# Two unrolled pairs on TensorE and pre-turned inputs in a hybrid attention, recurrence and mixture-of-experts kernel

## The diff under test

On TensorE alone, pairs 1 and 2 of the expert stage are written out in the program ahead of the loop, which then starts at pair 3; the other engines keep their loops from 1. A turned copy of `x`, turned copies of both layers' `p` and one array of parameter columns are laid out in HBM ahead of the launch, so the kernel's transposes of them, and the copies of the parameters out of PSUM, are gone. The turned `x` comes in four transfers of 256 KB, two ahead of the first weight unit and two behind it; `x` itself now lands after both units of `k0`. The waiting matmuls at the start (`keep_warm`) go from 14 to 20.

```diff
             pe.wait_ge(consts, 5)
-            pe.wait_ge(mix_landed, 16)
-            pe.transpose(bank(7, 0, 2 * KD), rows_in[0:2 * KD, :], ident[0:2 * KD, 0:2 * KD]).then_inc(prm_psum, 1)
-            pe.wait_ge(x_in, 16)
-            pe.wait_ge(x_in1, 16)
-            turn(res, lambda half: None, range(4), xT_psum)
...
-            keep_warm(6, 14)
+            keep_warm(6, 20)
-            def turn_rows():
-                pe.wait_ge(prm_ready, 1)
-                pe.wait_ge(rows_landed, 16 * 8)
-                pe.transpose(bank(7, 0, N_ROWS), rows_in[0:N_ROWS, :], ident[0:N_ROWS, 0:N_ROWS]).then_inc(prm_psum, 1)
...
-            attn_project(unit_of["k0"], (4, 5), fresh=normed(0), between={(0, 1): turn_rows})
+            attn_project(unit_of["k0"], (4, 5), fresh=normed(0))
...
-            turn_embedding(0, 0)
...
                     if p == WIDE - 1:
                         gather(it + 1)
-                        turn_embedding(1, turned_banks[1])
...
             full_item(0, first=True)
             half_item(0)
+            for pair in range(1, E // 2 - 1):
+                full_item(pair)
+                half_item(pair)
             pe.wait_ge(items_ready, 2)
             more = pe.value_load(ctl[0:1, ITEMS:ITEMS + 1], min_val=0, max_val=EXTRA // 2)
             pairs = pe.snap(more + E // 2)
-            with pe.Fori(1, pairs) as pair:
+            with pe.Fori(E // 2 - 1, pairs) as pair:
                 full_item(pair)
                 half_item(pair)
```

The transfers at the start, on SyncE and ScalarE:

```diff
+            def load_turned(k):
+                sp.dma_start(x_in_turned[:, 2 * k:2 * k + 2, :], x_turned[:, 2 * k:2 * k + 2, :]).then_inc(turned_in[k], 16)
+            for k in range(2):
+                load_turned(k)
+            load_unit(0, 0, dense_w[0])
+            for k in range(2, 4):
+                load_turned(k)
+            load_unit(0, 1, dense_w[1])
             for t in range(TB):
-                sp.dma_start(res[:, t, :], x[0, t * P:(t + 1) * P, :]).then_inc((x_in, x_in1)[t], 16)
-            load_dense(dense[0])
-            (eight transfers of parameter rows)
+                sp.dma_start(res[:, t, :], x[0, t * P:(t + 1) * P, :]).then_inc(x_in, 16)
...
-            act.dma_start(rows_in[0:2 * KD, :], ln_mix.rearrange("l (k p) -> (l k) p", p=P)).then_inc(mix_landed, 16)
-            act.wait_ge(prm_ready, 1)
-            norm_hi(0, MIX, range(4))
+            act.dma_start(prm[:], columns).then_inc(columns_landed, 16)
...
+            act.wait_ge(columns_landed, 16)
+            def first_hi(half):
+                for k in range(4 * half, 4 * half + 4):
+                    if k % 2 == 0:
+                        act.wait_ge(turned_in[k // 2], 16)
+                    a = act.activation(xh[:, k, :], x_in_turned[:, k, :], ACT.Copy, scale=col(MIX, k))
+                    if k % 2:
+                        a.then_inc(xh_ready, 1)
+            first_hi(0)
             split_dense(1)
-            act.wait_ge(x_in, 16)
-            act.wait_ge(x_in1, 16)
+            first_hi(1)
+            split_dense(2)
+            act.wait_ge(x_in, 32)
             squares(lambda t: region[:, 512 + D * t:512 + D * (t + 1)])
```

More of the change, by code:

```diff
@@ L150, in expert_units, with build @@
     return out
-def build(nc, x, p, ln_mix, ln_ffn, ln_ple, ln_final, attn_lambda_q1, attn_lambda_k1,
-          attn_lambda_q2, attn_lambda_k2, attn_subln, lru_conv_w, lru_conv_b, lru_gate_a_b,
-          lru_gate_x_b, lru_lambda, moe_w_router, dense_w, expert_w, rope, out):
+def build(nc, x, ln_final, attn_lambda_q1, attn_lambda_k1, attn_lambda_q2, attn_lambda_k2, moe_w_router,
+          rope, dense_w, expert_w, columns, x_turned, p_turned, out):
     slot_of, unit_of = {}, {}
@@ L196, in build @@
     scatter_banks = (2, 6, 3, 7)
-    gate_banks, embedding_banks, turned_banks = [(4, 5, 6, 7), (2, 3, 6, 7)], [((0, 1), (2, 3)), ((0, 1), (4, 5))], (0, 2)
+    gate_banks, embedding_banks = [(4, 5, 6, 7), (2, 3, 6, 7)], [((0, 1), (2, 3)), ((0, 1), (4, 5))]
     tiles = [(qb, h0, nh) for half in (0, 4) for qb, h0, nh in ((0, half, 4), (1, half, 2), (1, half + 2, 2))]
@@ L278, in build @@
         wT = [region[:, TB * D:TB * D + BANK], xn[:, 1, BANK:2 * BANK]]
-        rows_in = region[:, 256:256 + P]
+        x_in_turned = raw[:, SLOTS - 1, 0:KD * SEQ].rearrange("p (k t) -> p k t", k=KD)
         lam_in = region[0:1, 0:4 * HD].rearrange("p (i n) -> p i n", i=4)
@@ L286, in build @@
         hTl = region_r[:, 1024:2048].rearrange("p (k t) -> p k t", k=4)
-        p_in = [region[:, c:c + TB * DP].rearrange("p (t n) -> p t n", t=TB) for c in (1024, 1280)]
+        p_in = [region[:, c:c + KP * SEQ].rearrange("p (k t) -> p k t", k=KP) for c in (1024, 1280)]
         sig = region[:, 0:TB * BANK].rearrange("p (t n) -> p t n", t=TB)
@@ L327, in build @@
         hi_done, lo_done, unit_used = sem("hi_done"), sem("lo_done"), sem("unit_used")
-        x_in, x_in1, mix_landed, rows_landed, rope_in, lam_landed, rw_in, p_landed, lnf_in, stored = map(sem, (
-            "x_in", "x_in1", "mix_landed", "rows_landed", "rope_in", "lam_landed", "rw_in", "p_landed", "lnf_in", "stored"))
+        x_in, columns_landed, rope_in, lam_landed, rw_in, p_landed, lnf_in, stored = map(sem, (
+            "x_in", "columns_landed", "rope_in", "lam_landed", "rw_in", "p_landed", "lnf_in", "stored"))
         zeroed, consts, tri_ready = sem("zeroed"), sem("consts"), sem("tri_ready")
-        prm_psum, prm_ready = sem("prm_psum"), sem("prm_ready")
+        turned_in = [sem(f"turned_in{k}") for k in range(KD // 2)]
         lam_summed, lam_exp, lam_ready, lam_psum, nlam_ready = map(sem, (
@@ L349, in build @@
             "silu_done", "hid_ready", "hT_psum", "hTh_ready", "hTl_ready"))
-        pT_psum, pTh_ready, pTl_ready, gate_ready = map(sem, (
-            "pT_psum", "pTh_ready", "pTl_ready", "gate_ready"))
+        pTh_ready, pTl_ready, gate_ready = map(sem, (
+            "pTh_ready", "pTl_ready", "gate_ready"))
         xp_zero, xp_ready, conv_ready, scan_in, uh_ready, ul_ready = map(sem, (
@@ L406, in load_item @@
                         load_unit(s, half, expert_w[one, u].rearrange("e p n -> p (e n)"))
-            for t in range(TB):
-                sp.dma_start(res[:, t, :], x[0, t * P:(t + 1) * P, :]).then_inc((x_in, x_in1)[t], 16)
-            load_dense(dense[0])
[L412 to L422, removed]
+            def load_turned(k):
[6 more added lines that the diff above has]
+            load_unit(0, 1, dense_w[1])
+            for t in range(TB):
+                sp.dma_start(res[:, t, :], x[0, t * P:(t + 1) * P, :]).then_inc(x_in, 16)
             sp.dma_start(rope_sb, rope.rearrange("(t p) a f -> p t a f", p=P)).then_inc(rope_in, 16)
@@ L619, in transposed_project @@
                     mm.then_inc(unit_used, 1)
[L621 to L626, removed]
             def tokens(a, t):
@@ L720, in times_values @@
                 mm.then_inc(pv_done, 1)
-            attn_project(unit_of["k0"], (4, 5), fresh=normed(0), between={(0, 1): turn_rows})
+            attn_project(unit_of["k0"], (4, 5), fresh=normed(0))
             attn_project(unit_of["q0"], (6, 7), between={(1, 0): lambda: rot_transposes(0, (4, 5))})
             attn_project(unit_of["v0"], (0, 1), between={(1, 0): lambda: rot_transposes(1, (6, 7))})
-            pe.wait_ge(prm_ready, 2)
             pe.wait_ge(lam_ready, 1)
@@ L1091, in norm_hi @@
                     if k % 2 == 0:
-                        act.wait_ge(xT_psum, 4 * n + k // 2 + 1)
+                        act.wait_ge(xT_psum, 4 * n + k // 2 - 3)
                     a = act.activation(xh[:, k, :], ps[:, banks[k // 2], (k % 2) * SEQ:(k % 2 + 1) * SEQ], ACT.Copy,
@@ L1096, in norm_hi @@
                         a.then_inc(xh_ready, 1)
-            act.dma_start(rows_in[0:2 * KD, :], ln_mix.rearrange("l (k p) -> (l k) p", p=P)).then_inc(mix_landed, 16)
-            act.wait_ge(prm_ready, 1)
-            norm_hi(0, MIX, range(4))
+            act.dma_start(prm[:], columns).then_inc(columns_landed, 16)
+            act.wait_ge(consts, 5)
+            act.activation(ident_r, ident[:], ACT.Copy).then_inc(turners_ready, 1)
+            act.activation(mask_r[:, P:2 * P], mask[:], ACT.Copy).then_inc(turners_ready, 1)
+            act.activation(mask_r[:, 0:P], mask[:], ACT.Copy, scale=0.0).then_inc(turners_ready, 1)
+            act.wait_ge(columns_landed, 16)
[7 more added lines that the diff above has]
+            first_hi(0)
             split_dense(1)
-            act.wait_ge(x_in, 16)
-            act.wait_ge(x_in1, 16)
+            first_hi(1)
+            split_dense(2)
+            act.wait_ge(x_in, 32)
             squares(lambda t: region[:, 512 + D * t:512 + D * (t + 1)])
@@ L1182, in o_hi @@
                                    scale=gsub[:, 0:1]).then_inc(oh_ready, 1)
[L1184 to L1187, removed]
             split_dense(used("q0") + 1)
@@ L1226, in _ @@
             o_hi(2)
```

(48 more changed lines are left out.)

## The program it belongs to

```python
def reference(x, p, ln_mix, ln_ffn, ...):
    h = x
    for i in range(DEPTH):
        hn = rmsnorm(h, ln_mix[i])
        if i % 2 == 0:
            h = h + diff_attention(hn, ...)
            h = h + swiglu(rmsnorm(h, ln_ffn[i]), ffn_w_gate[j], ffn_w_up[j], ffn_w_down[j])
        else:
            h = h + recurrent_block(hn, ...)
            h = h + moe_swiglu(rmsnorm(h, ln_ffn[i]), moe_w_router[j], moe_w_gate[j], moe_w_up[j], moe_w_down[j])
        h = h + per_layer_embedding(h, p[i], ln_ple[i], ple_w_proj[i], ple_w_gate[i])
    return rmsnorm(h, ln_final)

def per_layer_embedding(h, p_i, ln_g, w_proj, w_gate):
    g = jax.nn.sigmoid(rmsnorm(h, ln_g) @ w_gate)
    return g * (p_i @ w_proj)
```

## Baseline

| | us |
|---|---|
| median of three runs | 1374.61 |
| lowest and highest | 1371.12, 1375.93 |
| the profiled execution, its own time | 1374.81 |
| its span in the trace | 1373.1 |
| PE busy | 1319.0 (96%) |
| DVE busy | 785.0 (57%) |
| ACT busy | 687.2 (50%) |

### Profiler output for the unedited kernel

One profiled execution on the slowest core, in us unless ns is written; L12 is line 12 of the kernel. 1 busy time (PEld: TensorE's weight loads), 2 busy tenths in 40 slices (PEclk: granted clock), 3 DMA queues, 4 the chain that ended last, 5 costly groups with the idle time before them and its releaser, 6 DMA issues.

```text
span 1373.1 us, 17444 instructions
## 1 busy us (share of the span) xinstructions
PE 1319.0 (96%) x6568; PEld 959.9 (70%) x6568; DVE 785.0 (57%) x785; ACT 687.2 (50%) x769; POOL 16.0 (1%) x23
## 2 busy tenths in 40 slices
PE   8998999999999889999999999989999989999997
PEld 7776788888899678873468873458884457885355
DVE  5565555445678788871178861158881048882026
ACT  5465643333769577740167750157760046771035
POOL 2100000000000000000000000000000000000000
PEclk9998999999999999999999999999999999999999
DMA  9510954343345479989999999999999999999990
GB/s 378 209 62 1 386 201 186 123 148 144 138 185 204 164 279 363 366 337 422 421 421 421 420 417 417 419 421 421 422 421 371 421 421 421 421 421 372 421 379 31
DMA packets 61175, 432.34 MB, mean 315 GB/s; under 512 B 7201, under 2 KB 7826, under 8 KB 8994
## 3 DMA queue, kind: packets, MB, share of 16 engines
q1 hardware_dynamic: 60210, 430.09, 77.0%
q10 hardware_dynamic: 720, 1.06, 0.2%
q0 software_dynamic: 160, 0.03, 0.0%
HBM read 430.11 MB, written 1.05 MB: 314 GB/s over the span
## 4 chain that ended last, share of the span: by engine, by line
PE 83%; DVE 5%; ACT 4%; DMA 4%; issue 3%; SPq 0%; DVEq 0%; ACTq 0%
PE ps L529 19%; PE ps L519 18%; PE ps L521 18%; PE ps L979 13%; PE ps L991 5%; DMA raw<-in_expert_w 3%; PE ps L885 2%; PE ps L903 1%; DVE w_lo L1593 1%; PE ps L949 1%; PE ps L688 1%; PE ps L609 1%; DVE xl L1598 1%; PE ps L611 1%; ACT w_hi L1062 1%
## 5 line engine op out<-in xcount | busy, mean ns | idle before, releaser
L1593 DVE TENSOR_TENSOR w_lo<-raw,w_hi 128x2048 fp32r<-128x2048 f32 x169 | 380.2, 2287 | 61.7 <-ACT w_hi L1073 44.6
L1073 ACT ACTIVATE w_hi<-raw 128x2048 fp32r<-128x2048 f32 x171 | 325.7, 1917 | 90.5 <-PE ps L529 88.6
L519 PE MATMUL ps<-w_hi,xh 128*128 128x512 f32 (+1 forms) x864 | 338.3, 393 | 14.2 <-DVE xl L1598 6.7
L521 PE MATMUL ps<-w_hi,xl 128*128 128x512 f32 (+1 forms) x864 | 335.1, 389 | 0.0
L529 PE MATMUL ps<-w_lo,xh 128*128 128x512 f32 (+1 forms) x864 | 225.1, 391 | 3.4 <-DVE w_lo L1593 2.5
L519 PEld LDWEIGHTS ps<-w_hi,xh 128*128 128x128 f32 x864 | 164.3, 190 | 51.1 <-issue 18.6
L1582 DVE TENSOR_TENSOR w_lo<-raw,w_hi 128x2048 fp32r<-128x2048 f32 (+1 forms) x68 | 154.8, 2279 | 73.7 <-PE ps L529 52.4
L979 PE MATMUL ps<-raw,w_hi_p 128*64 128x512 f32 (+1 forms) x1024 | 196.8, 541 | 0.0
L529 PEld LDWEIGHTS ps<-w_lo,xh 128*128 128x128 f32 x864 | 159.1, 189 | 44.0 <-DVE w_lo L1593 9.2
L521 PEld LDWEIGHTS ps<-w_hi,xl 128*128 128x128 f32 x864 | 164.2, 190 | 32.3
L1062 ACT ACTIVATE w_hi<-raw 128x2048 fp32r<-128x2048 f32 (+1 forms) x68 | 128.5, 1898 | 70.8 <-PE ps L529 63.8
(11 more groups left out here) (307 smaller groups left out, 1021.9 us busy)
## 6 DMA issues: line engine op xcount, KB each, us to landing
raw<-in_expert_w SPq DMA_DIRECT2D x336, 1024.0 KB, 14.6
raw<-in_dense_w SPq DMA_DIRECT2D x71, 1024.0 KB, 7.2
res<-in_x SPq DMA_DIRECT2D x2, 512.0 KB, 4.6
raw<-in_dense_w SPq DMA_DIRECT2D x2, 512.0 KB, 3.8
out<-xn SPq DMA_DIRECT2D x4, 256.0 KB, 2.5
region<-in_p ACTq DMA_DIRECT2D x2, 256.0 KB, 7.0
region<-in_ln_final ACTq DMA_DIRECT2D x1, 512.0 KB, 3.7
xn<-in_rope SPq DMA_DIRECT2D x1, 96.0 KB, 6.9
```

Of the source, the lines that this page charges most:

```text
L519: pe.matmul(b, a_hi[:, k, t * P:(t + 1) * P], hi(u, off, w), start=(first and k == 0), stop=False, skip_group_check=True)
L521: pe.matmul(b, a_lo[:, k, t * P:(t + 1) * P], hi(u, off, w), start=False, stop=False, skip_group_check=True)
L1073: act.activation(w_hi[:, (U0 + u) % HI_RING, :], raw[:, s, off:off + UNIT], ACT.Copy).then_inc(hi_done, 1)
L1593: dve.tensor_tensor(w_lo[:, (U0 + u) % LO_RING, :], raw[:, s, off:off + UNIT], w_hi[:, (U0 + u) % HI_RING, :].bitcast(F32), ALU.subtract). ...
```

## On the chip

About level: a run takes 0.31% less time than it did.

| | before | after |
|---|---|---|
| median, us | 1374.55 | 1368.61 |
| lowest and highest | 1371.12, 1377.19 | 1367.83, 1370.36 |
| the profiled execution, its own time | 1374.81 | 1369.09 |
| its span | 1373.1 | 1367.3 |

Each median is of six runs. The ratio of after to before is 0.9969, with a 95% interval of 0.9957 to 0.9980: faster by 0.2 to 0.4%. The medians lie 5.9 us apart and the ratio says 4.3 us. The prediction was 1359.4 us, 15.2 us faster, with a range of 1353 to 1366 us: the kernel ended above that range, and less than half of the gain came. In the later rounds one execution of the kernel before (4694.3 us) and one of the kernel with the start alone (7120.8 us) ran several times as long, and the ratios leave them out.

A forecast was written before the change was run, and what follows sets the result against it. TensorE was taken to bound both places changed, with DMA close behind in the expert stage. Start 4.9 + back edges 8.8 + transposes 2.0 - DMA 0.5 = 15.2 us, so 1359.4 us, range 1353 to 1366.

The forecast's parts named there:

- 0.5 us off for the weights' transfers: Expert stage: DMA must follow TensorE; its slack lets most of the gain through, so only 0.5 us is subtracted.
- one stretch of 20 us with 3.7 us in it: Expert stage at 1020 us: DMA ran at 343 GB/s over 20 us, 3.7 us of slack, because the ring was full.
- similar smaller gaps elsewhere: DMA pauses outside the stretch at 1020 us, expected to let most of the gain through; no size given for them.
- 2 x 4.4 = 8.8 us, both back edges vanish: Expert stage: two of three pair boundaries are TensorE back edges, 18.93 us against 14.50 at loop entry; both vanish, 8.8 us.
- the first unit arrives at 7 us, is split at 9 us, and all moves 4.9 us forward: Kernel start: about 1.5 MB suffices, half of turned x and one unit, so projections begin 4.9 us earlier than 13.83 us.
- dropping four transposes in five places: TensorE: the dropped short transposes of p, and those of the rows, give about 2 us.
- The rival: Written-out pairs: fetching longer TensorE code costs, say, 5 us a pair beyond the gain, ending about 1380 us; chance of slower 0.03.

The follow-up runs named there:

- the kernel with the start alone: The changed kernel with TensorE's loop back at pair 1, so only start, parameters and embeddings are changed: 1369.25 us, ratio 0.9975 to the kernel before.

## Looking back

### Why the prediction was wrong

**The main cause.** The prediction took 0.5 us off for the weights' transfers (the stream of weights), as pauses in them would let most of the gain through. That was the step that failed: the stream took about half of what TensorE gained or more, 6.4 us by the medians. In the kernel before, a pair of items took 214.3 us on TensorE's loop, with about 5 us in the back edge. A pair has 84 units of 1.049 MB, 88.1 MB, which at the 421 GB/s of the trace take 209.2 us. With the stream made lighter by an eighth, a pair of the changed kernel took 209.07 us. TensorE's need without the back edge and the stream's need are the same to 0.2 us, so there was no room left for the stream's own stops. And it does stop: an item's 42 units need 104.6 us at 421 GB/s. From residual addition to residual addition the full item took TensorE 132.4 us, so there the ring of 14 fills up, and near its end the transfers pause (393 GB/s over 10 us around 825 and 1035 us, 333 around 1245 us). The half item took 78 to 80 us, so it uses units faster than they arrive and has run the ring empty at the end of each pair. The pairs therefore took 210.5 and 212.2 us, with ScalarE waiting 1.02 and 2.69 us for a unit at their ends, and behind the loop a first weight unit that came late cost TensorE an idle stretch of 2.13 us. Two pairs of kernels show it with a number: the whole change gave 12.3 us by the medians when the expert units were made an eighth lighter (1372.32 to 1359.98 us), and with full units 5.9 us by the medians, 4.3 us by the ratio. So even with the stream out of the way some 3 us of the forecast 15.2 were missing by the medians (0.7 us by the profiled executions, 1374.00 and 1359.55 us). The start, below, was 1.7 us short in the traces; how much of the rest is spread between executions stays open.

The profile before held the figures. Over the whole stage the stream was short of 421 GB/s by 11.9 us, and the prediction looked at one stretch of 20 us with 3.7 us in it and took "similar smaller gaps elsewhere" as enough for 15 us. What had to be compared was the time of a pair, 214.3 us, with its bytes at the ceiling, 209.2 us, and then where in the pair the stream stands still and where TensorE runs out: a gap in the full item doesn't serve a wait at the end of the half item unless the ring is deep enough to carry it there. The page "Perfetto Trace Analysis" of the Trainium skill (section Roofline, on HBM use above 100%) puts the ceiling of a lone core at its 16 DMA engines, about 435 GB/s in all; the trace agrees to 3%, with 421 GB/s at a DMA share of 1.01.

**The back edges.** The step "2 x 4.4 = 8.8 us, both back edges vanish" was right in its mechanism. The idle time of TensorE there (3.19 and 3.11 us) and the matmuls at the lower clock behind it are gone at both boundaries. With the light stream, the kernel with the pairs written out gained 5.3 and 5.2 us from pair to pair, which is some 4.8 us for a boundary and 0.46 us for the transposes of `p`. With the full stream 3.8 and 2.0 us were left. The page "Runtime: NRT & Kernel Launch" of the Trainium skill (Instruction fetch mechanics) says that a taken branch whose target isn't in the current window forces a fetch before execution goes on; the 3.1 to 3.3 us of idle time at each back edge, and none at the entrance of the loop when no unit was late, agree with it, but no run here separates the fetch from the rest of the branch.

**The start.** The step "the first unit arrives at 7 us, is split at 9 us, and all moves 4.9 us forward" was too optimistic: the changed kernel's profile shows 3.2 us behind attention. Two things were off. ScalarE could begin the split at 8.59 us and not 7. The prediction counted 1.5 MB, half of the turned `x` and one unit, and that many bytes had indeed been moved in time, 1.57 MB by 7.0 us. But the unit was complete only some 1.5 us later, and by 8.5 us 2.10 MB had been moved, where half of `x`, the unit and the parameter columns make 1.63: so some 0.5 MB of the transfers issued behind the unit came before its last bytes. And TensorE, idle for 2.21 us in wait for it, ran part of the first unit at half the clock, 1.20 GHz for 2.40, from 12.1 to 15.1 us, at some 0.43 us a matmul for 0.23. That cost 1.6 us: 3.28 us of lead at the first matmul had become 1.6 us by its `w_lo` products (15.92 for 17.55 us). With 12 more waiting matmuls the clock stayed at 1.00. Then something that nobody had forecast gave 1.3 us back. Between 103 and 108 us the kernel before runs at the lower clock (0.90 and 0.75 over 100 to 105 and 105 to 110 us), and the changed kernel doesn't: its lead was 1.9 us at the first matmul behind a wait near 100 us (100.97 for 102.82) and 3.2 us behind attention. All three profiled kernels with the old start have this stretch and none of the five with the new start; why is open. With the new start and the loop as before, the trace had the unit 0.2 us earlier, no clock drop, and 5.0 us of lead. So the traces give 3 to 5 us for this start, depending on where the clock falls, and 1.3 us or more of either figure is the clock stretch near 105 us, which is luck and not the mechanism of the prediction.

**The transposes.** About 2 us were expected from dropping four transposes in five places. The half item of pair 0 took 77.15 us without them and 77.61 with them when the stream was light: 0.46 us each, 2.3 us for five, so the size was about right for TensorE. With the full stream the same half item took 77.90 us after the change and 77.58 before, so in the expert stage this gain, too, went to the stream.

**The loop's end.** The prediction had nothing there, and 2.9 us were lost. With TensorE's loop taken away altogether the way from the last half item's first residual addition to the one behind the loop was 72.62 us, with it 74.10, before the change 71.22. The wait for the transfer was there without a loop (1.30 us), so the loop's exit doesn't cause it. The other 1.5 us are the lower clock behind TensorE's idle stretch. What remains open is why it fell in two traces (idle for 2.13 and 2.29 us) and not in two others (1.73 and 2.10 us).

**The rival.** The strongest way to a slower end was that the longer program of TensorE stalls on its own fetches. It didn't: with the light stream the written-out pairs ran at 209.05 and 209.07 us, 5.2 to 5.3 us less than over a back edge.

### What to carry to other kernels

When an engine's loop overhead is to be removed, put the time of one pass beside the bytes of one pass at the rate that the trace shows as the ceiling; here 214.3 us stood against 209.2 us, so 5 us a pass was the most that could come, and the ring's stops took part of that. A queue that is busy at 98%, as here over the expert stage (11.9 of 710 us missing), but hardly makes anyone wait is a limit in waiting, and the quick test is a copy of the kernel that moves an eighth less: before the change it gains nothing, after it some 8.5 us. A lead won inside such a stage is capped by the stream. Whether one won ahead of it stays is less clear: 1.4 us were still 1.6 us in one pair of traces, and 1.2 of 5.2 us were given back in another.

### What the runs showed of the hardware

- The length of TensorE's idle stretch alone didn't tell whether the clock falls. At the start of the changed kernel 2.21 us without a matmul were followed by 3 us at half the clock; in three kernels with the same start program, whose idle stretches were 1.51, 1.24 and 0.61 us, the clock stayed up. Behind the expert stage it fell after 2.13 and 2.29 us and not after 1.73 and 2.10 us. And near 100 us, in attention, TensorE is idle for 1.94 us in all eight traces; the clock fell in the three with the old start and in none of the five with the new. A lead of 1.5 us in one trace can come from this alone.
- A back edge of TensorE's loop showed 3.1 to 3.3 us of idle time; entering the same loop the first time showed none when the weights weren't late.
- Transfers of one queue didn't finish strictly one after the other: when the first weight unit was complete at the start, at 8.6 us, some 0.5 MB of what was issued behind it had been moved as well (2.10 MB in all by 8.5 us, 1.63 MB of it the unit and what was issued ahead of it).
